# Layer 2's gates, pooling and last projection: tokens kept still, 512 weight columns moved in three fp32r products

### What is the reference?

```python
rows = x.shape[1] // GRID_W
# layer 0 (even): input projection, mLSTM heads, Fourier mixer, output projection, x = x + gate_x * y_x
...
# layer 1 (odd)
def _pool_mix(u, pool_w, scale, rows):
    parts = []
    for g, w in enumerate(POOL_WINDOWS):                      # (2, 4, 8, 16)
        ug = u[..., g * GROUP_C:(g + 1) * GROUP_C]            # GROUP_C = 512
        grid = ug.reshape(B, rows, GRID_W, GROUP_C)
        m = _box_mean(_box_mean(grid, 1, w), 2, w).reshape(B, T, GROUP_C)
        parts.append(m - ug)
    y = jnp.stack(parts, axis=2)
    y = jnp.einsum('btgc,gcd->btgd', y, pool_w).reshape(B, T, D_INNER)
    return y * scale

def _odd_branch(h, win, pool_w, scale, wout, rows):           # h (1, 1024, 1024)
    p = h @ win                                               # win (1024, 4096)
    y = _pool_mix(p[..., :D_INNER], pool_w, scale, rows) * jax.nn.silu(p[..., D_INNER:])
    return y @ wout                                           # wout (2048, 1024)
...
x = x + gate_x * _odd_branch(hx, ...)
return _rmsnorm(x, final_g)
```

### What does the change do?

The steps `z`, `pool` and `wd` now each keep 128 tokens still and move 512 weight columns, in three fp32r matmuls. The step `u` keeps its f32 form. For this the weights of `z`, `pool` and `wd` (20 of the 28 pairs) are split: ScalarE copies the pair to `s_hi` (4 slots), and the low part is written over the raw pair, by GpSimd for 18 pairs and by VectorE for 2. The stationary side is split as well: `own` and `um` by ScalarE (high) and VectorE (low), `y2` likewise. `z` and `pool` now leave tokens on partitions, so their gated product (`y2_tok`) is transposed on TensorE (`turn`, four transposes for each of four groups), scaled by VectorE and split, ahead of `wd`. The ring of pairs has 7 slots instead of 9, and the first 7 loads start at other points. Semaphores of an earlier spill are merged.

```diff
-RING, RING_LATE = 4, 9
+RING, RING_LATE = 4, 7
+SPLIT_SLOTS = 4
...
-LATE_STEPS = (("z", 0), ("z", 1), ("u", 0), ("z", 2), ("u", 1), ("pool", 0), ("z", 3), ("u", 2), ("pool", 1), ("wd", 0), ("u", 3),
-              ("pool", 2), ("wd", 1), ("pool", 3), ("wd", 2), ("wd", 3))
+LATE_STEPS = (("z", 0), ("z", 1), ("u", 0), ("z", 2), ("u", 1), ("pool", 0), ("z", 3), ("u", 2), ("turn", 0), ("pool", 1), ("wd", 0),
+              ("u", 3), ("turn", 1), ("pool", 2), ("wd", 1), ("turn", 2), ("pool", 3), ("wd", 2), ("turn", 3), ("wd", 3))
...
-    late_slots = list(range(RING, RING_LATE)) + [(len(TILES) + i) % RING for i in range(RING)]
+    late_slots = [RING, RING + 1] + [(len(TILES) + i) % RING for i in range(RING)] + [RING + 2]
     LATE_PAIRS = len(LATE) // 2
     LATE_SLOT = [late_slots[i % RING_LATE] for i in range(LATE_PAIRS)]
     LATE_LOADS = [(SLOT + LATE_SLOT[:i + 1]).count(LATE_SLOT[i]) for i in range(LATE_PAIRS)]
+    SPLITS = [i for i in range(LATE_PAIRS) if LATE[2 * i][0] != "u"]
+    BY_DVE = [n for n, i in enumerate(SPLITS) if LATE[2 * i] in (("wd", 8), ("wd", 12))]
+    BY_POOL = [n for n in range(len(SPLITS)) if n not in BY_DVE]
...
+        two_tiles = 2 * size([P, D])
+        for i, to in enumerate((H2, H2 + two_tiles, KV_END - two_tiles - size([P, D]) // 2)):
+            w_two[RING + i] = at(f"w_two{RING + i}", [P, 2, D], F32, to)
+        two_at = [HR - two_tiles * (RING - i) for i in range(RING)] + [H2, H2 + two_tiles, KV_END - two_tiles - size([P, D]) // 2]
+        s_lo = [at(f"s_lo{i}", [P, 2, D], F32R, to) for i, to in enumerate(two_at)]
+        s_hi = [at(f"s_hi{i}", [P, 2, D], F32R, H2 - two_tiles + (i + 1 if i == 0 else i + 2) * two_tiles * (i > 0))
+                for i in range(SPLIT_SLOTS)]
...
+        def split_low(eng, n):
+
+            i = SPLITS[n]
+            eng.wait_ge(s_high, n + 1)
+            s = LATE_SLOT[i]
+            return eng.tensor_tensor(s_lo[s][:].rearrange("p t d -> p (t d)"), w_two[s][:].rearrange("p t d -> p (t d)"),
+                                     s_hi[n % SPLIT_SLOTS][:].bitcast(F32).rearrange("p t d -> p (t d)"), ALU.subtract)
...
-                    wait_used(sp, TILES[len(TILES) - RING_LATE + i])
+                    wait_used(sp, TILES[len(TILES) - RING + i - 2])
...
+            for i in range(late, RING_LATE - 1):
                 load_late(i)
             RE.read(sp, ("wo", KB - 1))
+            load_late(RING_LATE - 1)
...
+            for n in BY_POOL:
+                split_low(pool, n).then_inc(s_low, 1)
...
-                pe.wait_ge(w_landed[LATE_SLOT[i]], 16 * LATE_LOADS[i])
-                return w_two[LATE_SLOT[i]]
+                if i not in SPLITS:
+                    pe.wait_ge(w_landed[LATE_SLOT[i]], 16 * LATE_LOADS[i])
+                    return w_two[LATE_SLOT[i]], None
+                n = SPLITS.index(i)
+                if n in BY_DVE:
+                    pe.wait_ge(s_low_dve, BY_DVE.index(n) + 1)
+                else:
+                    pe.wait_ge(s_low, BY_POOL.index(n) + 1)
+                return s_hi[n % SPLIT_SLOTS], s_lo[LATE_SLOT[i]]
+
+            def turn(g):
+
+                dst = RE.take(pe, ("turn", g))
+                pe.wait_ge(y2_set, g + 1)
+                for m in range(4):
+                    ins = pe.transpose(dst[:, m * P:(m + 1) * P], y2_tok[g % 2][:, m * P:(m + 1) * P], ident[:])
+                ins.then_inc(RE.done, 1)
 
             for n, g in LATE_STEPS:
-                if n in ("z", "u"):
+                if n == "z":
 
                     dst = RE.take(pe, (n, g))
-                    if n == "u":
-                        pe.wait_ge(pm_done, g + 1)
-                    src = own if n == "z" else pm[g % 2]
+                    for k in range(KB):
+                        if k % 4 == 0:
+                            hi, lo = late_pair()
+                        if g == 0:
+                            pe.wait_ge(own_low, k + 1)
+                        at_k = lambda a: a[:, k % 4 // 2, k % 2 * 512:k % 2 * 512 + 512]
+                        ins = three(dst, own_hi[:, k, :], own_lo[:, k, :], at_k(hi), at_k(lo), k == 0, k == KB - 1)
+                        if k == 3:
+                            ins.then_inc(late_used, 1)
+                    ins.then_inc(RE.done, 1)
+                elif n == "u":
+
+                    dst = RE.take(pe, (n, g))
+                    pe.wait_ge(pm_done, g + 1)
                     for m in range(4):
                         if m % 2 == 0:
-                            two = late_pair()
+                            two, _ = late_pair()
                         for k in range(KB):
-                            if (n, g, m) == ("z", 0, 0):
-                                pe.wait_ge(own_done, k + 1)
-                            ins = pe.matmul(dst[:, m * P:(m + 1) * P], two[:, m % 2, k * P:(k + 1) * P], src[:, k, :],
+                            ins = pe.matmul(dst[:, m * P:(m + 1) * P], two[:, m % 2, k * P:(k + 1) * P], pm[g % 2][:, k, :],
                                             start=(k == 0), stop=(k == KB - 1))
                         if m == 1:
                             ins.then_inc(late_used, 1)
@@ -1271,16 +1326,17 @@
 
                     dst = RE.take(pe, (n, g))
                     RE.read(pe, ("u", g))
-                    two = late_pair()
-                    for m in range(4):
-                        for k in range(4):
-                            c = slice(k % 2 * 512 + m * P, k % 2 * 512 + (m + 1) * P)
-                            ins = pe.matmul(dst[:, m * P:(m + 1) * P], two[:, k // 2, c], um[g % 2][:, k, :],
-                                            start=(k == 0), stop=(k == 3))
+                    hi, lo = late_pair()
+                    for k in range(4):
+                        at_k = lambda a: a[:, k // 2, k % 2 * 512:k % 2 * 512 + 512]
+                        ins = three(dst, um_hi[g % 2][:, k, :], um_lo[g % 2][:, k, :], at_k(hi), at_k(lo), k == 0, k == 3)
                     ins.then_inc(RE.done, 1)
+                elif n == "turn":
+                    if g < GROUPS - 1:
+                        turn(g)
                 else:
 
-                    RE.read(pe, ("pool", g))
+                    pe.wait_ge(y2_low, g + 1)
                     if g == 0:
                         pe.wait_ge(x1_std, 1)
                     last = g == GROUPS - 1
@@ -1290,10 +1346,13 @@
                     for m, half in steps:
 
                         if m % 2 == 0 and half == 0 and not last:
-                            two = late_pair()
-                        src = pairs[m // 2] if last else two
-                        ins = pe.matmul(ps[3][:, half, :], y2[g % 2][:, m, :], src[:, m % 2, half * 512:half * 512 + 512],
-                                        start=(g == 0 and m == 0), stop=(last and m == 3))
+                            if m and g == GROUPS - 2:
+                                turn(GROUPS - 1)
+                            pair = late_pair()
+                        hi, lo = pairs[m // 2] if last else pair
+                        c = slice(half * 512, half * 512 + 512)
+                        ins = three(ps[3][:, half, :], y2_hi[g % 2][:, m, :], y2_lo[g % 2][:, m, :], hi[:, m % 2, c],
+                                    lo[:, m % 2, c], g == 0 and m == 0, last and m == 3)
                         if last:
...
+            split_next = [0]
+
+            def split_highs(count):
+
+                for n in range(split_next[0], split_next[0] + count):
+                    i = SPLITS[n]
+                    act.wait_ge(w_landed[LATE_SLOT[i]], 16 * LATE_LOADS[i])
+                    if n >= SPLIT_SLOTS:
+                        wait_late(act, SPLITS[n - SPLIT_SLOTS])
+                    act.activation(s_hi[n % SPLIT_SLOTS][:].rearrange("p t d -> p (t d)"),
+                                   w_two[LATE_SLOT[i]][:].rearrange("p t d -> p (t d)"), ACT.Copy).then_inc(s_high, 1)
+                split_next[0] += count
+
             between(0)
             for h in range(HEADS):
                 for j in range(NCH):
@@ -1677,6 +1749,8 @@
             for m, half in WO_STEPS:
                 used(("wo", m, half))
                 if half:
+                    if m >= KB - 2:
+                        split_highs(1)
                     RE.read(act, ("wo", m))
                     if m >= 2:
                         act.wait_ge(x1_added, m - 1)
@@ -1687,19 +1761,52 @@
 
                 dst = RE.wait(act, ("x1t", half))
                 act.activation(x2[:, half * 512:half * 512 + 512], dst, ACT.Copy).then_inc(RE.out(("x1t", half)), 1)
+            split_highs(1)
             for k in range(KB):
+                if k == KB // 2:
+                    split_highs(1)
                 act.wait_ge(xn_set, k + 1)
-                act.activation(own[:, k, :].rearrange("p (r c) -> p r c", c=OWN_W), of_own(xn)[:, k], ACT.Identity,
```

(178 more changed lines are left out.)

### What does the profiler show before the change?

The page is one execution under the profiler, slowest core; times in us unless marked ns, Lnnn a source line. Parts: engine busy times, 40 slices in busy tenths (PEclk is TensorE's granted clock), DMA queues, the critical chain, the costliest instruction groups (busy, mean ns, idle before and its releaser), DMA issues.

```text
span 901.8 us, 13450 instructions; the slowest of 8 cores (889.8 to 901.8 us)
## 1 busy us (share of the span) xinstructions
PE 843.7 (94%) x4970; PEld 721.2 (80%) x4970; DVE 423.7 (47%) x539; ACT 320.1 (35%) x485; POOL 291.8 (32%) x182
## 2 busy tenths in 40 slices
PE   4998999999897999798999999999998999899996
PEld 3426899899897998698997796787785899799872
DVE  4729758821330114732151266367459455596002
ACT  6826231253031222433437164273375132220001
POOL 1522111304323440324555527429329345200000
PEclk9998999999897999999999999999999999989998
DMA  8965154216713122542466235035142446999930
GB/s 271 322 209 124 47 146 183 55 66 165 166 37 107 42 73 91 167 166 70 119 192 224 94 94 187 24 113 168 48 129 101 163 143 201 320 343 308 293 140 23
DMA packets 44936, 133.82 MB, mean 148 GB/s; under 512 B 11992, under 2 KB 15832, under 8 KB 43592
## 3 DMA queue, kind: packets, MB, share of 16 engines
q1 hardware_dynamic: 35656, 126.93, 44.3%
q10 hardware_dynamic: 9216, 6.03, 2.5%
HBM read 119.25 MB, written 13.70 MB: 147 GB/s over the span
## 4 chain that ended last, share of the span: by engine, by line
PE 65%; DVE 9%; DMA 7%; POOL 6%; issue 3%; ACT 3%; DVEq 3%; POOLq 2%; ACTq 1%; SPq 0%
PE ps L870 14%; PE ps L871 13%; PE ps L872 13%; PE ps L1265 7%; POOL w_lo L497 4%; PE ps L1174 4%; PE ps L895 3%; PE ps L1295 3%; PE ps L1181 2%; DMA hw_scratch<-wt_lo 2%; DMA w_raw<-in_tiles 2%; POOLq L858 2%; PE ps L1278 2%; DMA ada<-in_ada_w 1%; DVE k_t L1880 1%
## 5 line engine op out<-in xcount | busy, mean ns | idle before, releaser
L497 POOL TENSOR_TENSOR w_lo<-w_raw,w_hi 128x1024 fp32r<-128x1024 f32 x70 | 176.2, 2522 | 293.4 <-ACT w_hi L1320 289.7
L870 PE MATMUL ps<-w_hi,h_hi 128*128 128x256 f32 x320 | 94.0, 294 | 2.6 <-DVE w_t L1935 2.6
L871 PE MATMUL ps<-w_lo,h_hi 128*128 128x256 f32 x320 | 93.5, 292 | 0.0
L872 PE MATMUL ps<-w_hi,h_lo 128*128 128x256 f32 x320 | 93.5, 292 | 0.0
L870 PE MATMUL ps<-hw,w_hi 128*128 128x368 f32 (+1 forms) x256 | 87.8, 343 | 0.0
L1320 ACT ACTIVATE w_hi<-w_raw 128x1024 fp32r<-128x1024 f32 x70 | 73.1, 1053 | 40.3 <-DMA w_raw<-in_tiles 38.2
L871 PE MATMUL ps<-hw,w_hi 128*128 128x368 f32 (+1 forms) x256 | 86.4, 337 | 0.0
L872 PE MATMUL ps<-hw,w_lo 128*128 128x368 f32 (+1 forms) x256 | 86.2, 337 | 0.0
L870 PE MATMUL ps<-h_hi,w_hi 128*128 128x512 f32 (+1 forms) x216 | 77.7, 360 | 4.5 <-DVE h_lo L1797 4.5
L1174 PE MATMUL ps<-p_buf,v_tok 128*128 128x368 f32 (+7 forms) x320 | 74.4, 377 | 5.8 <-DVEq L2132 5.4
L1174 PEld LDWEIGHTS ps<-p_buf,v_tok 128*128 128x128 f32 x320 | 53.5, 190 | 30.1 <-issue 12.1
(11 more groups left out here) (291 smaller groups left out, 1676.2 us busy)
## 6 DMA issues: line engine op xcount, KB each, us to landing
w_raw<-in_tiles SPq DMA_DIRECT2D x74, 512.0 KB, 4.2
w_two<-in_tiles SPq DMA_DIRECT2D x28, 1024.0 KB, 6.4
ada<-in_ada_w SPq DMA_DIRECT2D x32, 512.0 KB, 4.8
ada_buf<-in_ada_w SPq DMA_DIRECT2D x16, 512.0 KB, 16.2
x_raw<-in_x_tok SPq DMA_DIRECT2D x8, 512.0 KB, 15.8
hw<-hw_scratch SPq DMA_DIRECT2D x2, 1600.0 KB, 9.4
st_scratch<-st ACTq DMA_DIRECT2D x14, 192.0 KB, 7.5
kt_scratch<-k_t SPq DMA_DIRECT2D x2, 1280.0 KB, 9.9
```

The source lines that it names most:

```text
L497: return eng.tensor_tensor(w_lo[s][:], w_raw[s][:], w_hi[s][:].bitcast(F32), ALU.subtract).then_inc(w_low, 1)
L870: pe.matmul(dst, ah, bh, start=start, stop=False)
L871: pe.matmul(dst, ah, bl, start=False, stop=False)
L872: return pe.matmul(dst, al, bh, start=False, stop=stop)
```

### How long did it take before?

| what | value |
|---|---|
| time, median of 3 | 907.46 us (904.9 to 936.7) |
| profiled execution, its own time | 903.77 us |
| span of its slowest core (core 7) | 901.8 us |
| spans of the 8 cores | 889.8 to 901.8 us |
| granted TensorE clock, mean by core | 0.968 to 0.976 |
| busy over the span: PE, PEld, DVE, ACT, POOL | 94%, 80%, 47%, 35%, 32% |
| DMA | 133.82 MB, mean 148 GB/s |
| chain that ended last | PE 65%, DVE 9%, DMA 7%, POOL 6% |
| busy from 800 to 880 us (80 us): PE, DVE, ACT, POOL | 80.00, 29.52, 6.06, 0.00 us |

### What was predicted before the run?

TensorE was taken to bound the kernel; its work shrinks 12 to 16 us, not all reaching the end. TensorE ends near 882 instead of 893.3 us, with 8.5 us behind: 895.5 us, range 886 to 908.

### Faster or slower?

Slower: a run takes 3.7% more time than it did.

| kernel | median | runs | ratio to the kernel before |
|---|---|---|---|
| before | 907.02 us | 4 (904.9 to 936.7) | |
| changed | 941.4 us | 4 (936.12 to 943.14) | 1.0367, 95% interval 1.0328 to 1.0406 |

The change makes the kernel slower by 3.7%, some 34 us. One of the four runs of the kernel before (936.7 us) fell in a slower state of the chip, with a lower granted clock on some cores; medians here are of all runs, and ratios with an interval leave such runs out. The profiled execution took 941.71 us, with spans of 925.1 to 940.2 us over the cores (889.8 to 901.8 before).

A forecast was written before the change was run, and what follows sets the result against it.

The forecast's parts named there:

- TensorE's work shrinks by 12 to 16 us: Layer 2's changed products: 70.3 us of matmuls become 52 to 55 us, plus 2 to 3.6 us of transposes.
- GpSimd takes 90 us for its share and sets the pace of the pairs: Splitting 18 pairs on GpSimd from near 776 us takes 90 us, ending nearer 875, with the last projection's 5 us behind.
- The low parts delay the boxes, and so the first pooled projection, by some 3 us: In layer 2, the low parts of the first gate input hold back box means and first pooled projection some 3 us.
- The strongest way to the other side, a mutual stretch of a quarter that makes the last pair late, 916 us: GpSimd's 90 us and VectorE's boxes stretch each other by a quarter: last pair near 898 us, kernel about 916 us.
- The chance of 0.05: For the whole kernel, the chance given to its becoming slower by over 2%.
- Two slots fewer: In the ring of weight pairs, two slots fewer leave DMA at the same pace of some 90 us.
- The DMA's own pace of some 90 us: Weight loads, 28 MB with DMA already at 0.92, keep the same pace of some 90 us.

### Why was the prediction wrong?

**Main cause.** To split the weights, GpSimd got 18 subtracts that read two tensors of SBUF for about 81 us at their own speed (18 x 4.5), and while one ran, VectorE's instructions with two SBUF inputs, and its copies, stood still. VectorE makes the box means, the pooled inputs that TensorE needs. VectorE's part of layer 2 grew from 50.0 to 106.7 us; only 12 us of that is added work, since with GpSimd's subtract cut to 16 columns it was busy 62.4 us. The last pooled input was ready 85.5 us after the end of layer 1 (875.8 us) instead of 50.8 us (832.7), TensorE idled for 45 instead of 12 us, layer 2 took 149.9 instead of 119.9 us, and the kernel went from 907.02 to 941.4 us. Two runs show that it is the reading and not the load: with GpSimd as busy on constant writes the ratio was 0.988 (0.969 to 1.006) instead of 1.037, and with the same number of subtracts on unused tiles beside the old products, nobody waiting for them, layer 2 took 146 to 149 us over the cores instead of 130 to 132, on a chip with a lower granted clock.

The Trainium skill, in SBUF — State Buffer, section "Who interferes with whom", states the mechanism: "A DVE instruction with two SBUF inputs contends with a GpSimd instruction that reads SBUF", not with one that only writes, and whoever comes first holds the shared pair for its whole instruction. The traces agree: a sum of 2640 elements took 7.17 us beside subtracts, 2.91 us beside writes; a copy of 176 elements took 4.54 us beside subtracts of 4.5 us and 1.33 us beside subtracts of a quarter's length. VectorE's subtracts of 512 elements with one input in PSUM kept their 0.69 us throughout.

**TensorE's work shrinks by 12 to 16 us: right.** In fp32r a matmul of 512 columns took 0.23 us at the full clock, the upper end of the 0.215 to 0.23 forecast (the 0.17 us of 368 columns, scaled by columns, give 0.237). With GpSimd's subtracts cut to 16 columns and the products of full size, TensorE was busy 101.1 us in layer 2, against 119.4 us for the old products on the same chip, at a mean clock of 0.86 in both. That is 18 us there (17 in the mean of the cores); times 0.86 it is an estimate of some 15 us at full clock.

**GpSimd takes 90 us for its share and sets the pace of the pairs: the size near, the role wrong.** It was busy 94.5 us, 5.26 us a pair, of which 4.5 us is its own speed and the rest its waits for VectorE. (The Trainium skill, GPSIMD Engine Reference, section 3.1, gives 4497 ns for a `tensor_tensor` add of 2048 f32 elements; an unheld subtract of that size took 4.52 us here.) But it stood idle 46 us waiting for ScalarE, which mostly waited for pairs to land; the DMA share was only 0.08 from 830 to 840 us and 0.09 from 860 to 870, while pairs that a late TensorE had not used kept their slots. So GpSimd ended at 923.4 us and not at 866 to 875. TensorE's waits, by the trace, ended with VectorE and not with a pair; only near the end, from 893 to 909 us, was a late pair on the chain, where TensorE idled 2.8 us. Supply and held copies together are worth some 6 us in the mean: over the cores the stage took 120 to 126 us with GpSimd as busy on writes, and 115.5 to 119.3 us with hardly any work on it.

**The low parts delay the boxes, and so the first pooled projection, by some 3 us: this step failed.** Counted from the end of layer 1, TensorE began the first pooled projection at 41.0 us instead of 26.5, which is 14.5 us later and not 3, and the last pooled input came 34.7 us later. The forecast took VectorE's durations from a stage in which GpSimd had been idle (0.00 us busy from 800 to 880 us) and kept them for one in which GpSimd was to be filled. The signs stood in the trace of before: 40 of VectorE's 50 us in layer 2 were copies or instructions with two SBUF inputs, some 50 us with the low parts that the change adds, and in layer 1, where both engines worked, a sum of 368 elements took 2.46 us instead of 0.54 beside a subtract of GpSimd. Two loads of 81 and 50 us that exclude each other need some 130 us, and layer 2 had 120. With the reading taken out and GpSimd still writing, the ratio was 0.988 where the forecast's 895.5 us is 0.987; its interval (0.969 to 1.006) is too wide to call the rest of the sum confirmed by it.

**The strongest way to the other side, a mutual stretch of a quarter that makes the last pair late, 916 us: the cause named, its size and its path wrong.** GpSimd's subtracts were stretched by a sixth (5.26 against 4.5 us), but VectorE's instructions were stretched by 44 us on 62, about 70%, because an instruction of 0.3 us can wait 4.5 us: the low part of the gate input took 1359 ns in the mean for 128 elements, where it is 347 ns undisturbed. And the loss came through late pooled inputs and not through the last pair. The chance of 0.05 was too low for it.

**A cost that the forecast left out:** TensorE, made to wait, fell to 1.2 GHz. The granted clock over layer 2 was 0.84 instead of 0.95, and matmuls of 512 columns were 0.43 us apart right behind the waits instead of 0.23. With the subtracts alone beside the old products, on the other chip, it was 0.80 to 0.83 over the cores instead of 0.85 to 0.87. So the smaller work took nearly the same busy time, 104.5 against 107.5 us, and its gain was lost as well.

**Two slots fewer: rightly judged small.** The ring of seven slots alone, in the kernel before, gave a ratio of 1.0013 (0.9955 to 1.0071). The DMA's own pace of some 90 us was not put to the test, as its share over layer 2 fell from 0.67 to 0.54.

What stays open is how the 30 us of layer 2 divide between waits and the lower clock to the microsecond, and whether the later end of layer 1 on the slowest core (790.3 against 781.9 us) has to do with the change; a VectorE addition of 368 elements was held there too (4.67 us), but cores differ there by more than that in every kernel.

### What carries over to other kernels?

Before giving an idle GpSimd work that reads SBUF, add up its instructions and those of VectorE that have two SBUF inputs or are plain copies: they exclude each other, so their sum, and not the larger, is the least that the stage takes, and VectorE's part must not stand in front of the critical engine. A duration read from a stage in which the other engine is idle holds only while it stays idle. Cutting GpSimd's instruction into pieces shortens each wait (4.5 to 1.3 us here) and gave back less than half of the loss (14 of 35.5 us); a GpSimd instruction that only writes left VectorE's two-input instructions alone (2.91 us for 2640 elements) though not its copies (1.63 us for one of 0.24), and VectorE's subtracts with a second input from PSUM were not held at all (0.69 us). Look for the hold in your own trace first: the same instruction with two durations while GpSimd works.

### What did the runs show of the hardware?

- A VectorE copy of 176 elements, 0.24 us alone, took 4.54 us beside a GpSimd subtract of 2048 columns, 1.63 us beside writes of some 1.9 us each, and 1.33 us beside subtracts of 512.
- A VectorE sum of 2640 elements with both inputs in SBUF took 2.91 us alone and beside GpSimd's writes, 3.83 us beside subtracts of 512 columns and 7.17 us beside subtracts of 2048. Subtracts with one input in PSUM kept their length.
- The hold works both ways: two GpSimd subtracts took 13.11 us where VectorE's sums came between, against 4.52 us for one that did not have to wait.
- With four times as many, four times shorter GpSimd instructions the two engines take turns, and GpSimd's total rose by 26 us, from 94.8 to 121.0 us.
